# A hybrid decoder layer on eight cores: other order of small transfers, half sums on VectorE, last store from ScalarE

## The chip, the cores and the metric

The kernel runs on all 8 cores of one Trainium2 chip. Each core computes 256 of the 2048 positions, with the 128 positions before them as a halo. Nothing is exchanged between cores. The time is device microseconds of the slowest core.

## The reference

One layer, in float32. x is (2048, 1024), w_in has 3328 columns in the eight parts below, w_out is (1024, 1024).

```python
xn = rms_norm(h, norm_g)
proj = jnp.einsum('bsd,de->bse', xn, w_in)
q, k, v, g_attn, b_gate, c_gate, h_in, g_conv = jnp.split(proj, offs, axis=-1)
q = partial_rope(q.reshape(B, S, N_Q_HEADS, HEAD_DIM), pos)
k = partial_rope(k.reshape(B, S, N_KV_HEADS, HEAD_DIM), pos)
attn = sliding_window_sink_attention(q, k, v, sinks)   # window 128, 8 query heads, 2 key heads
y_attn = attn * jax.nn.silu(g_attn)
y_conv = b_gate * causal_short_conv(c_gate * h_in, conv_w)   # width 3
y_conv = y_conv * jax.nn.silu(g_conv)
mix = jnp.concatenate([y_attn, y_conv], axis=-1)
h = h + jnp.einsum('bse,ed->bsd', mix, w_out)
return rms_norm(h, final_g)
```

## The kernel before

x lies transposed in SBUF, 8 depth tiles of 128 partitions by 384 positions (W = 384). Every product is made in three passes over numbers split into a high and a low part of type fp32r: high by high, low by high, high by low. ScalarE writes the high part (`x_hi`, `w_split[..., 0]`), VectorE the low part as a difference (`x_lo`, `w_split[..., 1]`).

The weights are 34 items of 128 x 1024 in the order of `ITEMS` (L56): K, V, Q0 to Q3, then the items of the gates and the convolution (G, H, C, B), the attention's gates (A), and eight of w_out (O). `w_raw` holds 8 of them, `w_split` 6.

The first six items (K, V, Q) are made by `first_products` (L1032), piece by piece as the transfers come: `PIECES` names for each piece the depth tiles k0 to k1 and the items j0 to j1. Pieces 0 and 1 are depth tile 0 (K and V, then Q), 2 and 3 depth tile 1, 4 and 5 tiles 2 and 3, 6 and 7 tiles 4 and 5, 8 to 10 the last two. K and V give 3 groups of three products per depth tile (into ps_t, ps_o, ps_proj), Q 2 groups into ps_s for each item range, twelve rows for two tiles. A piece that begins with item 0 also brings its tiles of x. For each piece ScalarE makes x_hi and the weights' high part (`split_piece`, L510), then VectorE x_lo and the low part (L723), then TensorE multiplies. All engines work in the order of the program.

SyncE's queue issues nearly all loads (L388 to L417): for each piece x's tiles (L390) and the weights (L392), behind piece 3 rope's table, the sinks, the taps and the bias of the halo (L395 to L398), then whole items; item j's load waits for the low part of item j - 8. `G_FIN_SLOT` and `ROWS_SLOT` say behind which load the final norm's weights and the rows of x for the residual are issued; the latter wait for q's and p's transposes. ScalarE's queue issues g_in (the first norm's weights, L640) and the weights of piece 1 (L642). The sinks, taps and bias share one semaphore, `consts_in`, on which VectorE waits in slot 5 and ScalarE before the first scores.

The first norm's sum of squares: ScalarE squares x in two halves (`square_half`), VectorE folds each half from 1536 to 768 to 384 columns (`add_squares`, L737), and TensorE sums over partitions by products with a column of ones, 3 tiles by 2 halves (`sums`, L1071), at the start of item 6. POOL takes the power (r), ScalarE applies r to K, V and Q; `spread_r` (L1080) turns r to a row, which ScalarE copies to r_all and r_half.

From item 6 on all engines follow a plan of slots written by hand: in slot s TensorE makes item s (`product`, 24 groups), ScalarE splits item s + `HI_AHEAD`, VectorE item s + `LO_AHEAD`, and the constants `..._SLOT` place the small steps: rope, turns of q and k, scores (`QK_SLOT`), turns of the probabilities, products with v, and the gates and taps by the item's place. `..._AT` is the depth step of the item ahead of which TensorE makes a step.

At the end the output is made in five parts (`PARTS`); VectorE adds the residual, ScalarE squares, POOL takes the power, VectorE finishes parts 0 and 2, ScalarE 1, 3 and 4, and SyncE stores all five in the order 0, 1, 3, 2, 4 (L415 to L423).

## Time and profile before

| | |
|---|---|
| median of 3 runs | 136.03 us (135.53 to 136.34) |
| the profiled execution's own time | 135.56 us |
| its span on the slowest core (core 0) | 134.0 us |
| spans of the eight cores | 134.0, 128.5, 132.4, 128.6, 129.1, 132.6, 128.8, 132.7 us |
| TensorE busy, core 0 | 119.2 us, 89% of the span |
| VectorE, ScalarE, POOL busy | 93.0, 86.1, 27.9 us |
| the chain that ended last | 82% TensorE, 7% the transfer of x |
| small transfers, from issue to landing | rope 48 KB 6.4 us, sinks 4 KB 5.8, taps 6 KB 6.4, bias 0.5 KB 7.7, g_in 4 KB 3.3 |

Times within a trace count from the first instruction of that core. In a timeline, "x3" at the end of a row is a count of like instructions in a run, and what stands in brackets is how long the engine was idle before it and who ended that. ACT is ScalarE, DVE VectorE, PE TensorE, PEld its weight load, SP SyncE; a q behind the name is the engine's sequencer, which issues transfers. PEclk is the granted clock of TensorE as a share of 2.4 GHz.

### The profile page before, as it was taken

How to read it: one execution, taken by the hardware profiler on the slowest of the kernel's cores; microseconds unless marked ns; L12 is line 12 of the kernel's file. 1: busy time of each engine (PE TensorE's matmuls, PEld its weight loads, DVE VectorE, ACT ScalarE, POOL GpSimd, SP SyncE). 2: the span in 40 equal slices, each digit the busy share in tenths (PEclk: the TensorE clock that was granted, in tenths of full speed). 3: DMA queues.
4: the chain of work that ended last, by engine and by line, in shares of the span. 5: the costliest groups of instructions: out<-in, count | busy, mean ns of one | idle time of the engine just before them, and what ended most of it. 6: DMA issues, size and time to landing. Idle time of an engine off the chain costs nothing.

```text
span 134.0 us, 2688 instructions; the slowest of 8 cores (128.5 to 134.0 us)
## 1 busy us (share of the span) xinstructions
PE 119.2 (89%) x828; PEld 111.5 (83%) x828; DVE 93.0 (69%) x168; ACT 86.1 (64%) x180; POOL 27.9 (21%) x39
## 2 busy tenths in 40 slices
PE   4796079999999999989999999999999999999910
PEld 4673079989899999989999999999999988888900
DVE  1432366891689489999879799699686889912660
ACT  3540589805779898745988798849989674102361
POOL 3000000000023101302007226944494000000530
PEclk9999757999999999999999999999999999999995
DMA  3748999409999981796134435500099500000044
GB/s 72 197 105 237 300 347 307 181 0 312 256 293 311 334 314 68 267 295 216 28 143 159 159 86 177 212 0 0 2 329 422 196 2 0 2 5 0 0 157 157
DMA packets 11055, 22.27 MB, mean 166 GB/s; under 512 B 1424, under 2 KB 6288, under 8 KB 11040
## 3 DMA queue, kind: packets, MB, share of 16 engines
q1 hardware_dynamic: 10368, 21.82, 49.0%
q10 hardware_dynamic: 672, 0.27, 0.7%
q8 instruction: 7, 0.11, 0.3%
q14 instruction: 8, 0.07, 0.2%
HBM read 21.04 MB, written 1.05 MB: 165 GB/s over the span
## 4 chain that ended last, share of the span: by engine, by line
PE 82%; DMA 7%; SPq 3%; DVE 2%; issue 2%; ACTq 1%; ACT 0%; POOLq 0%; DVEq 0%
PE ps_proj L1066 43%; PE ps_s L1172 8%; DMA x<-in_x_t 7%; PE ps_s L1044 6%; PE ps_t L1172 4%; PE ps_s L1134 3%; PE ps_o L1164 3%; PE ps_t L1044 2%; PE ps_r L1172 2%; PE ps_o L1172 2%; PE ps_proj L1044 2%; PE ps_o L1044 2%; PE ps_t L1149 1%; PE ps_r L1076 1%; SPq L392 1%
## 5 line engine op out<-in xcount | busy, mean ns | idle before, releaser
L1066 PE MATMUL ps_proj<-x_hi,w_split 128*128 128x256 f32 (+1 forms) x320 | 60.9, 285 | 0.0
L1066 PEld LDWEIGHTS ps_proj<-x_hi,w_split 128*128 128x128 f32 x320 | 50.8, 190 | 0.1
L1066 PE MATMUL ps_proj<-x_lo,w_split 128*128 128x256 f32 (+1 forms) x160 | 45.2, 282 | 0.0
L720 DVE TENSOR_TENSOR w_split<-w_raw,w_split 128x1024 fp32r<-128x1024 f32 x28 | 35.4, 1270 | 3.1 <-ACT w_split L508 2.7
L508 ACT ACTIVATE w_split<-w_raw 128x1024 fp32r<-128x1024 f32 x28 | 29.5, 1057 | 6.3 <-PE ps_proj L1044 5.5
L1066 PEld LDWEIGHTS ps_proj<-x_lo,w_split 128*128 128x128 f32 x160 | 30.5, 190 | 0.2
L733 DVE TENSOR_TENSOR w_split<-w_raw,w_split 128x512 fp32r<-128x512 f32 (+2 forms) x11 | 8.0, 738 | 4.4 <-ACT w_split L519 4.4
L728 DVE SCALAR_TENSOR_TENSOR x_lo<-x,g_in,x_hi 128x384 fp32r<-128x384 f32 x8 | 4.7, 615 | 9.0 <-ACT x_hi L516 9.0
L1044 PE MATMUL ps_s<-w_split,x_hi 128*128 128x512 f32 x32 | 10.2, 398 | 0.8 <-DVE w_split L733 0.8
L448 POOL TENSOR_TENSOR x<-x,r_all 128x256 f32<-128x256 f32 x4 | 4.7, 1163 | 25.2 <-DVE x L845 25.2
L589 ACT ACTIVATE probs<-probs,neg_max 128x128 f32<-128x128 f32 x16 | 6.2, 391 | 4.8 <-DVE neg_max L896 4.8
L1172 PE MATMUL ps_s<-w_split,mix_hi 128*128 128x512 f32 x32 | 9.2, 394 | 0.0
L1044 PE MATMUL ps_t<-w_split,x_hi 128*128 128x256 f32 x16 | 3.9, 333 | 5.7 <-DVE w_split L733 5.6
L1044 PEld LDWEIGHTS ps_t<-w_split,x_hi 128*128 128x128 f32 x16 | 3.0, 222 | 7.0 <-issue 6.8
L516 ACT ACTIVATE x_hi<-x,g_in 128x384 fp32r<-128x384 f32 x8 | 4.6, 609 | 6.5 <-DMA x<-in_x_t 5.6
L519 ACT ACTIVATE w_split<-w_raw 128x512 fp32r<-128x512 f32 (+2 forms) x11 | 7.1, 661 | 2.3 <-DMA w_raw<-in_w_items 2.3
L440 POOL TENSOR_TENSOR r<-mean_eps,minus_half 128x3 f32<-128x3 f32 x1 | 0.9, 866 | 34.6 <-DVE mean_eps L747 34.6
L1044 PEld LDWEIGHTS ps_s<-w_split,x_hi 128*128 128x128 f32 x32 | 5.9, 196 | 1.9 <-issue 1.0
L695 ACT ACTIVATE q_st<-q_rows 128x512 fp32r<-128x512 f32 x2 | 1.3, 632 | 9.5 <-DVE q_rows L985 9.5
L1172 PEld LDWEIGHTS ps_s<-w_split,mix_hi 128*128 128x128 f32 x32 | 5.6, 188 | 0.9
L1044 PE MATMUL ps_s<-w_split,x_lo 128*128 128x512 f32 x16 | 6.2, 390 | 0.0
L1172 PE MATMUL ps_t<-w_split,mix_hi 128*128 128x512 f32 x16 | 5.8, 392 | 0.0
(147 smaller groups left out, 225.6 us busy)
## 6 DMA issues: line engine op xcount, KB each, us to landing
w_raw<-in_w_items SPq DMA_DIRECT2D x30, 512.0 KB, 7.4
w_raw<-in_w_items SPq DMA_DIRECT2D x6, 256.0 KB, 9.0
x<-in_x_t SPq DMA_DIRECT2D x3, 384.0 KB, 9.5
x<-in_g_final SPq DMA_DIRECT2D x1, 512.0 KB, 7.2
q_rows<-in_x_own SPq DMA_DIRECT2D x1, 512.0 KB, 4.4
probs<-in_x_own SPq DMA_DIRECT2D x1, 512.0 KB, 4.8
out<-q_rows SPq DMA_DIRECT2D x2, 256.0 KB, 2.2
x<-in_x_t SPq DMA_DIRECT2D x2, 192.0 KB, 4.0
```

Of the source, the lines that this page charges most:

```text
L448: pool.tensor_tensor(tile, tile, r_all[:, HALO:], ALU.mult).then_inc(y_scaled, 1)
L508: act.activation(w_split[:, j % SPLIT, 0], w_raw[:, j % RAW], ACT.Copy).then_inc(w_hi, 1)
L516: act.activation(x_hi[:, k], x[:, k], ACT.Copy, scale=g_in[:, k:k + 1])\
L519: act.activation(w_split[:, j0:j1, 0, rows], w_raw[:, j0:j1, rows], ACT.Copy)\
L589: act.activation(probs[:, un % 2, i], probs[:, un % 2, i], ACT.Exp, bias=neg_max[:, un, i:i + 1], scale=SCALE, accum_out=row_sum[:, un, i: ...
L720: dve.tensor_tensor(w_split[:, j % SPLIT, 1], w_raw[:, j % RAW], w_split[:, j % SPLIT, 0].bitcast(F32), ALU.subtract).then_inc(w_lo, 1)
L728: dve.scalar_tensor_tensor(x_lo[:, k], x[:, k], g_in[:, k:k + 1], x_hi[:, k].bitcast(F32), ALU.mult, ALU.subtract)\
L733: dve.tensor_tensor(w_split[:, j0:j1, 1, rows], w_raw[:, j0:j1, rows], w_split[:, j0:j1, 0, rows].bitcast(F32), ALU.subtract)\
L1044: mm = pe.matmul(dst, (x_hi, x_lo)[v][:, k, b * P:(b + 1) * P], w_split[:, j0:j1, w, k * P:(k + 1) * P], start=k == 0 and n == 0, stop=k = ...
L1066: mm = pe.matmul(bank(j), w_split[:, j % SPLIT, w, k * P:(k + 1) * P], (x_hi, x_lo)[v][:, k, W - n:], start=k == 0 and i == 0, stop=k == K ...
L1134: mm = pe.matmul(ps_s[:, i // 2, (i % 2) * 2 * P:(i % 2 + 1) * 2 * P], q_st[:, g * GROUP + i, b * P:(b + 1) * P], k_st[:, 2 * g + part, b ...
L1172: return pe.matmul(ps_out[i], (mix_hi, mix_lo)[v][:, ITEMS[j][1], b * P:(b + 1) * P], w_split[:, j % SPLIT, w, c0:c1], start=first, stop=last)
```

## The change

SyncE no longer issues x's first tile, ScalarE does, ahead of g_in; SyncE issues piece 1's weights. Rope's table goes out behind the last piece, taps, sinks and bias behind load 7, each with a semaphore of its own; VectorE waits for the sinks in slot 8, ScalarE for the taps before its first tap and for the bias before the first scores. VectorE adds the two folded halves (768 columns), then folds to 384, and TensorE's sums are 3 products. ScalarE issues the store of part 4. The order of the items changes in a few places (G2 ahead of H1 and G1, H3 ahead of B1, O0 ahead of O4, O5 ahead of O7), ScalarE's splits run 4 items ahead, and several steps move by a slot or so.

```diff
-ITEMS = [..., ('C', 0), ('G', 1), ('H', 1), ('C', 1), ('G', 2), ('H', 2), ('B', 0), ('C', 2), ('B', 1), ('H', 3), ('C', 3), ..., ('O', 4), ('O', 0), ('O', 1), ('O', 6), ('O', 2), ('O', 3), ('O', 7), ('O', 5)]
+ITEMS = [..., ('C', 0), ('G', 2), ('H', 1), ('G', 1), ('C', 1), ('H', 2), ('B', 0), ('C', 2), ('H', 3), ('B', 1), ('C', 3), ..., ('O', 0), ('O', 4), ('O', 1), ('O', 6), ('O', 2), ('O', 3), ('O', 5), ('O', 7)]
-HI_AHEAD = 5
+HI_AHEAD = 4
-SQUARE_SLOT = [1, 2]
+SQUARE_SLOT = [2, 3]
-SPREAD_SLOT = 6
-SPREAD_AT = 5
-R_SLOT = 6
+SPREAD_SLOT = 7
+SPREAD_AT = 4
+R_SLOT = 7
-K_OUT_SLOT = 5
-V_HIGH_SLOT = 5
+K_OUT_SLOT = 6
+V_HIGH_SLOT = 6
-V_LOW_SLOT = 7
-K_ROPE_SLOT = 6
-Q_ROPE_SLOT = [7, 8]
-K_TURN_SLOT = 9
-Q_TURN_SLOT = [8, 11]
-QK_TURN_AT = 3
-K_HIGH_SLOT = 9
-Q_HIGH_SLOT = [8, 11]
+V_LOW_SLOT = 6
+K_ROPE_SLOT = 7
+Q_ROPE_SLOT = [8, 9]
+K_TURN_SLOT = 8
+Q_TURN_SLOT = [9, 11]
+QK_TURN_AT = 2
+K_HIGH_SLOT = 8
+Q_HIGH_SLOT = [9, 12]
-K_SPREAD_SLOT = 10
+K_SPREAD_SLOT = 12
-TURN_SLOT = [15, 18, 19, 22]
+TURN_SLOT = [15, 17, 19, 22]
-ROWS_SLOT = 28
-G_FIN_SLOT = 21
+ROWS_SLOT = 30
+G_FIN_SLOT = 25
+SINK_SLOT = 8
-ROPE_AFTER = 3
+ROPE_AFTER = 10
...
             for i, (k0, k1, j0, j1) in enumerate(PIECES):
                 rows = slice(k0 * P, k1 * P)
-                if j0 == 0:
+                if j0 == 0 and i:
                     sp.dma_start(x[:, k0:k1], x_t[:, k0:k1]).then_inc(x_piece_in[i], 16)
-                if i != 1:
-                    sp.dma_start(w_raw[:, j0:j1, rows], ...)
+                sp.dma_start(w_raw[:, j0:j1, rows], ...)
                 if i == ROPE_AFTER:
                     sp.dma_start(rope_raw, rope[0:ROT_DIM]).then_inc(rope_in, 16)
-                    sp.dma_start(sink[:, :], sinks.partition_broadcast(P)).then_inc(consts_in, 16)
-                    sp.dma_start(taps[:, :, :], taps_t).then_inc(consts_in, 16)
-                    sp.dma_start(before_bias[:, :], halo_bias).then_inc(consts_in, 16)
             for j in range(FIRST, RAW):
                 load_w(j)
+            sp.dma_start(taps[:, :, :], taps_t).then_inc(taps_in, 16)
+            sp.dma_start(sink[:, :], sinks.partition_broadcast(P)).then_inc(sinks_in, 16)
+            sp.dma_start(before_bias[:, :], halo_bias).then_inc(bias_in, 16)
...
-            for i in (0, 1, 3, 2, 4):
+            for i in (0, 1, 3, 2):
...
+            act.dma_start(x[:, 0:1], x_t[:, 0:1]).then_inc(x_piece_in[0], 16)
             act.dma_start(g_in[:, :], g_in_t).then_inc(g_in_in, 16)
-            k0, k1, j0, j1 = PIECES[1]
-            act.dma_start(w_raw[:, j0:j1, k0 * P:k1 * P], ...)
...
             finish(4)
+            b, c0, c1 = PARTS[4]
+            act.wait_ge(act_finished, 3)
+            act.dma_start(out[b, :, c0:c1], h[b][:, c0:c1]).then_inc(stored, 16)
...
             def add_squares(i):
                 dve.wait_ge(half_squared, i + 1)
-                dve.tensor_tensor(squares[i][:, 0:2 * W], squares[i][:, 0:2 * W], squares[i][:, 2 * W:], ALU.add)
-                dve.wait_ge(half_folded, i + 1)
-                dve.tensor_tensor(square_sums[:, i], squares[i][:, 0:W], squares[i][:, W:2 * W], ALU.add)
+                low, high = squares[i][:, 0:2 * W], squares[i][:, 2 * W:]
+                dve.tensor_tensor(low, low, high, ALU.add).then_inc(squares_folded, 1)
+            def add_halves():
+                a, b = (half[:, 0:2 * W] for half in squares)
+                dve.wait_ge(squares_folded, 2)
+                dve.tensor_tensor(b, a, b, ALU.add).then_inc(squares_folded, 1)
+                dve.wait_ge(squares_folded, 3)
+                dve.tensor_tensor(square_sums, b[:, 0:W], b[:, W:], ALU.add).then_inc(squares_added, 1)
...
             def sums():
-                pe.wait_ge(half_added, 2)
+                pe.wait_ge(squares_added, 1)
                 for b in range(TILES):
-                    for i in range(2):
-                        mm = pe.matmul(sums_of[:, b:b + 1], square_sums[:, i, b * P:(b + 1) * P], ones[:, :],
-                                       start=i == 0, stop=i == 1)
+                    mm = pe.matmul(sums_of[:, b:b + 1], square_sums[:, b * P:(b + 1) * P], ones[:, :],
+                                   start=True, stop=True)
```

## Rows read from the trace of the kernel before

**Rows 1.** List of cores: span and mean granted clock of TensorE.

```profile
core 0: 134.0 us, clock 0.963
...
core 4: 129.1 us, clock 0.991
```

**Rows 2.** Timeline, matmuls of core 0: start, duration, engine, line, [idle before <- who].

```profile
6.42 0.47 PE L1044 MATMUL ps_t<-w_split,x_hi 128*128 128x256 f32 x2 [0.95 <-DVE w_split L733]
...
17.62 0.77 PE L1044 MATMUL ps_t<-w_split,x_hi 128*128 128x256 f32 x2 [4.68 <-DVE w_split L733]
```

**Rows 3.** The same timeline of core 3, then core 4 (two rows).

```profile
13.23 0.48 PE L1044 MATMUL ps_t<-w_split,x_hi 128*128 128x256 f32 x2 [0.43 <-DVE w_split L733]
...
7.06 0.77 PE L1044 MATMUL ps_t<-w_split,x_hi 128*128 128x256 f32 x2 [1.11 <-DVE w_split L733]
...
16.60 0.70 PE L1044 MATMUL ps_s<-w_split,x_hi 128*128 128x512 f32 x2 [0.61 <-DVE w_split L733]
```

**Rows 4.** Windows, core 0 (four), core 3 (one); last: PEclk, DMA share, GB/s.

```profile
8.00:9.00 1.00, 1.00 (x5) 0.56 (x3) 0.76 (x2) 0.42 (x1) 0.00 (x0) 1.00 0.26 59
9.00:10.00 1.00, 0.89 (x7) 0.81 (x7) 0.00 (x0) 0.37 (x1) 0.00 (x0) 1.00 0.09 12
10.00:11.00 1.00, 0.53 (x5) 0.32 (x3) 0.64 (x1) 0.26 (x1) 0.00 (x0) 1.00 0.60 185
...
16.00:17.00 1.00, 0.00 (x0) 0.00 (x0) 1.00 (x3) 0.57 (x1) 0.00 (x0) 0.50 1.02 341
...
8.00:9.00 1.00, 0.72 (x3) 0.66 (x4) 0.88 (x3) 0.35 (x1) 0.00 (x0) 1.00 1.12 234
```

**Rows 5.** Timeline, ScalarE of core 0 (three rows), then core 3.

```profile
4.47 0.62 ACT L516 ACTIVATE x_hi<-x,g_in 128x384 fp32r<-128x384 f32 x1 [0.93 <-DMA g_in<-in_g_in_t]
...
9.63 0.63 ACT L519 ACTIVATE w_split<-w_raw 128x512 fp32r<-128x512 f32 x1 [1.19 <-DMA w_raw<-in_w_items]
14.82 1.12 ACT L516 ACTIVATE x_hi<-x,g_in 128x384 fp32r<-128x384 f32 x2 [4.56 <-DMA x<-in_x_t]
...
10.47 0.62 ACT L516 ACTIVATE x_hi<-x,g_in 128x384 fp32r<-128x384 f32 x1 [0.34 <-DMA x<-in_x_t]
```

**Rows 6.** Timeline, SyncE's issues on core 0: start, time that the issue took.

```profile
3.45 0.50 SPq L395 DMA_DIRECT2D u<-in_rope  x1
...
5.42 0.43 SPq L390 DMA_DIRECT2D x<-in_x_t  x1
...
12.51 4.46 SPq L392 DMA_DIRECT2D w_raw<-in_w_items  x3
```

**Rows 7.** Page, part 6: transfers by issue, KB each, median us to landing.

```profile
x<-in_x_t SPq DMA_DIRECT2D x3, 384.0 KB, 9.5
...
taps<-in_taps_t SPq DMA_DIRECT2D x1, 6.0 KB, 6.4
before_bias<-in_halo_bias SPq DMA_DIRECT2D x1, 0.5 KB, 7.7
```

**Rows 8.** Chain that ended last, core 0: start, duration, groups of first products.

```profile
20.52 0.64 PE ps_o L1044 x3
...
26.42 0.36 PE ps_proj L1044 x3
26.78 2.75 PE ps_s L1044 x12
```

**Rows 9.** Chain, core 0: turn of rope, sums, idle before scores; timeline, ScalarE core 3.

```profile
34.42 0.47 PE ps_proj L1093 x6
34.89 1.43 PE ps_r L1076 x12
...
58.05 0.35 issue
...
35.93 0.53 ACT L684 ACTIVATE r_all<-ps_r 128x384 f32<-128x384 f32 x1
```

**Rows 10.** Groups by line and form, VectorE: an add of 768 columns.

```profile
L739 DVE TENSOR_TENSOR attn_o<-attn_o 128x768 f32<-128x768 f32 x1 | 1.0, 951 | 0.0
```

**Rows 11.** Timeline, SyncE's last three stores on core 0.

```profile
130.72 1.31 SPq L422 DMA_DIRECT2D out<-probs  x3
```

More of the change, by code:

```diff
@@ L125 @@
 assert K_OUT_SLOT <= V_HIGH_SLOT and SQUARE_SLOT[0] <= SQUARE_SLOT[1] and Q_ROPE_SLOT[0] >= K_ROPE_SLOT
-ROWS_SLOT = 28
-G_FIN_SLOT = 21
+assert all("C" not in (a[0], b[0]) or a[0] != b[0] for a, b in zip(ITEMS, ITEMS[1:]))
+TH = 4
+assert all(ITEMS.index((kind, n)) < ITEMS.index((kind, n + 1)) for kind in "HCB" for n in range(3))
+APPLIED = [ITEMS.index(i) + 2 if i[0] == "A" else ITEMS.index(("B", i[1])) + 1 for i in GATES]
+assert all(at <= ITEMS.index(later) for at, later in zip(APPLIED, GATES[TH:]))
+ROWS_SLOT = 30
+G_FIN_SLOT = 25
+SINK_SLOT = 8
+assert SINK_SLOT < QK_SLOT[0]
 WARM_UP = 12
-TH = 4
 STEPS_ROPE = 4
-ROPE_AFTER = 3
+ROPE_AFTER = 10
 HALF = ROT_DIM // 2
@@ L250, in hybrid_layer @@
         g_in_in = sem("g_in_in")
-        consts_in = sem("consts_in")
+        taps_in = sem("taps_in")
+        sinks_in = sem("sinks_in")
+        bias_in = sem("bias_in")
         rope_in = sem("rope_in")
@@ L271, in hybrid_layer @@
         half_squared = sem("half_squared")
-        half_folded = sem("half_folded")
-        half_added = sem("half_added")
+        squares_folded = sem("squares_folded")
+        squares_added = sem("squares_added")
         r_half_done = sem("r_half_done")
@@ L388, in _ @@
                 rows = slice(k0 * P, k1 * P)
-                if j0 == 0:
+                if j0 == 0 and i:
                     sp.dma_start(x[:, k0:k1], x_t[:, k0:k1]).then_inc(x_piece_in[i], 16)
-                if i != 1:
-                    sp.dma_start(w_raw[:, j0:j1, rows], w_items[j0:j1, :, rows].rearrange("j p c -> p j c"))\
-                        .then_inc(w_piece_in[i], 16)
+                sp.dma_start(w_raw[:, j0:j1, rows], w_items[j0:j1, :, rows].rearrange("j p c -> p j c"))\
+                    .then_inc(w_piece_in[i], 16)
                 if i == ROPE_AFTER:
                     sp.dma_start(rope_raw, rope[0:ROT_DIM]).then_inc(rope_in, 16)
-                    sp.dma_start(sink[:, :], sinks.partition_broadcast(P)).then_inc(consts_in, 16)
-                    sp.dma_start(taps[:, :, :], taps_t).then_inc(consts_in, 16)
-                    sp.dma_start(before_bias[:, :], halo_bias).then_inc(consts_in, 16)
             for j in range(FIRST, RAW):
                 load_w(j)
+            sp.dma_start(taps[:, :, :], taps_t).then_inc(taps_in, 16)
+            sp.dma_start(sink[:, :], sinks.partition_broadcast(P)).then_inc(sinks_in, 16)
+            sp.dma_start(before_bias[:, :], halo_bias).then_inc(bias_in, 16)
             for j in range(RAW, N):
@@ L580, in copy_before @@
                 if un % BLOCKS == 0:
-                    act.wait_ge(consts_in, 48)
+                    act.wait_ge(bias_in, 16)
                     act.activation(dst, scores, ACT.Identity, bias=before_bias[:, :]).then_inc(before_copied, 1)
@@ L625, in first_tap @@
                 act.wait_ge(conv_step, STEPS_CONV * n + 1)
+                if n == 0:
+                    act.wait_ge(taps_in, 16)
                 act.activation(y[:, MIX_TILE["B", n]], u[:, n, 0:T], ACT.Copy, scale=taps[:, 0, n:n + 1])\
@@ L738, in add_squares @@
                 dve.wait_ge(half_squared, i + 1)
-                dve.tensor_tensor(squares[i][:, 0:2 * W], squares[i][:, 0:2 * W], squares[i][:, 2 * W:], ALU.add)\
-                    .then_inc(half_folded, 1)
-                dve.wait_ge(half_folded, i + 1)
-                dve.tensor_tensor(square_sums[:, i], squares[i][:, 0:W], squares[i][:, W:2 * W], ALU.add)\
-                    .then_inc(half_added, 1)
+                low, high = squares[i][:, 0:2 * W], squares[i][:, 2 * W:]
[6 more added lines that the diff above has]
+                dve.tensor_tensor(square_sums, b[:, 0:W], b[:, W:], ALU.add).then_inc(squares_added, 1)
             def mean_square():
@@ L926, in _ @@
                         add_squares(i)
+                if s == SQUARE_SLOT[1]:
+                    add_halves()
                 if s == ROPE_TABLE_SLOT:
@@ L934, in _ @@
                     mean_square()
-                    dve.wait_ge(consts_in, 48)
+                if s == SINK_SLOT:
+                    dve.wait_ge(sinks_in, 16)
                     dve.tensor_scalar(neg_sink[:, :], sink[:, :], -1.0, None, ALU.mult).then_inc(sink_negated, 1)
```

6 lines of the change are left out of this document (2 added, 4 removed).

## The prediction

> **What bounds the kernel now.** I read the list of cores first: core 0 sets the span with 134.0 us, core 4 needs 129.1 [rows 1]. The eight fall into two groups, 0, 2, 5 and 7 at 132.4 to 134.0 and 1, 3, 4 and 6 at 128.5 to 129.1, one of each group among each two neighbours (0-1, 2-3, 4-5, 6-7). So the question is what separates them, and the timeline of TensorE's matmuls answers it. On core 0 the products of the first pieces begin at 6.42 and then stop: 4.68 us of idle end at 17.62, when the pieces of depth tiles 2 and 3 come (the fifth piece) [rows 2]. Core 3 makes the same restart at 13.23 after 0.43 us of idle [rows 3]. Behind the opening, TensorE has no gap on any core until the scores of the first unit, where 0.35 us is idle [rows 9], and none from there to its end. The time is therefore opening, plus TensorE's work, plus the end.
>
> Why core 0 restarts late: ScalarE there sits from the split of piece 3 (9.63) to the high part of x's tiles 2 and 3 (14.82), waiting for their transfer for 4.56 us; on core 3 the same wait is 0.34 us [rows 5]. The queue of transfers shows that this x transfer is issued at 5.42, behind rope's table, the sinks, the taps and the halo's bias, the first of which goes out at 3.45 [rows 6]: four issues, 1.97 us. And the windows of one microsecond show a hole: on core 0 the engines move 59 GB/s from 8 to 9, 12 from 9 to 10, and only then 185, while core 3 moves 234 from 8 to 9 [rows 4]. 59 KB + 12 KB is about what the four small transfers carry (48 + 4 + 6 + 0.5 KB), and the taps and the bias take 6.4 and 7.7 us to land for next to no bytes [rows 7]. Cores 2, 5 and 7 show the same hole from 8 to 10.5. I read it as: on these cores x's tiles stand behind the small transfers and wait until their packets are through.
>
> **The change, part by part.** All terms stand against the profiled execution: span 134.0, its run 135.56, so 1.56 us lie outside; the median of the runs, 136.03, is another 0.47 above.
>
> *The three small transfers behind load 7, rope's behind the last piece.* SyncE issues x's tiles 2 and 3 at 3.45 instead of 5.42, and everything behind them up to 1.97 us sooner. Transfer landing: on core 3, with no hole, it was 10.4 (x_hi starts on it at 10.47 [rows 5]), so now 8.4 to 10.4. ScalarE's order puts the split of piece 3 ahead of it, which starts at 9.63 on core 0 [rows 5], and x_hi can start half a microsecond later, at 10.1. From x_hi to TensorE's restart it is 2.80 us on core 0 (14.82 to 17.62) and 2.76 on core 3 (10.47 to 13.23) [rows 2, 3, 5]. So the restart comes at 12.9 instead of 17.62: 4.7 us. The bound on the small side is core 3's 13.23, 4.4.
> The clock goes with it. On core 0 the granted clock is 0.50 at 16 to 17, that is 1.2 of 2.4 GHz, after the idle stretch, and core 3 has 1.00 throughout [rows 4]. The first six groups of three products after the restart run at that level: 0.64 us each against 0.36 later [rows 8], five times 0.28, and about 0.4 on the first: 1.8 us. With an idle stretch of well under a microsecond, as on core 3, the level stays and this is given back. Together 6.5 us (5.8 to 7.0).
> What is late next: pieces 5 to 10. On core 3 they cost TensorE one more wait of 0.25, on core 4 0.61 [rows 3]; they are issued up to 2 us sooner now, so I put them at nothing, up to 0.3. Rope's table is needed by the turn behind the first products, which core 0 reaches at 34.42 [rows 9], 27.9 then. SyncE ends the last pieces' issues at 16.97 [rows 6], 15.0 then, and with the 9.5 us that x's tiles take to land [rows 7] rope is there by 25 even so. Taps, sinks and bias are needed later still, so their new waits (ScalarE's first tap, VectorE in slot 8, ScalarE's first scores) cost nothing while they land before 35 us. If the small packets make a hole again, behind load 7, it delays load 8, whose split has 2 us or more to spare.
>
> *ScalarE issues x's first tile, SyncE the first two weight pieces.* g_in's issue moves from 1.06 to about 1.49, behind x's tile on ScalarE's queue. ScalarE's first x_hi waited for g_in until 4.47 [rows 5], so the first product comes later by the 0.43 of one issue, or by more if g_in's 4 KB is held behind the tile. On core 0 this is hidden: 6.4 + 0.4 and four piece-products (two of three groups of 0.36, two of about 1.38, half of 2.75 [rows 8]: 4.9 us) end at 11.7, ahead of 12.9. On core 4 it isn't: its first product is at 7.06 and runs slowly (0.77 for the two that take core 0 0.47 [rows 2, 3]), so there it counts 0.4 and the gain of the opening is only the later wait of 0.61 and part of the rest, about 1.0 less 0.4.
> The Trainium skill, DMA: Bandwidth & Descriptors, section Issuing engines are not separate DMA queues, says that transfers of all issuing engines end on the same 16 engines, so that the second queue saves only issue time; by that rule this swap is worth at most one issue. The Trainium skill, DMA: Bandwidth & Descriptors, section Specifications, says that descriptors below 512 bytes are done as read-modify-write. Were that the whole of it, all eight cores would have the hole, and four don't (core 3 in [rows 4]), so by the trace it isn't the whole.
>
> *Half sums on VectorE.* TensorE's sums go from six products to three: the chain has 1.43 us for them [rows 9], on the path, so 0.72 is saved. VectorE adds one add of 768 columns (0.95 [rows 10]) and drops one of 384: at most 0.95 more, ahead of its split for item 6. On core 3 that split ended 0.5 us before it was needed and VectorE would now be about 0.4 later; I take 0, at most 0.5.
>
> *The new plan of items and slots, one split less ahead.* ScalarE's order around r stays (splits of 6 to 9, k, v, then 10 and 11, r_all); r's spread moves from item 6 to item 7, about 2.2 us later, but r_all was copied only at 35.93 [rows 9], behind splits, so it still isn't late. ScalarE splits four items ahead, still more than 8 us before use. In slot 8 ScalarE now waits for k's turn, and q's second rows, split 12 and the first tanh stand behind it; by the durations around it VectorE then idles about 1 us and TensorE not at all. The nearest margin is the first scores, which need q_lo of slot 12: I get it within 0.2 us of TensorE's arrival, so today's 0.35 stays. Bounds: -0.35 to +1.0. ROWS_SLOT 30 takes loads 29 and 30 out from behind the wait for p_turned; nothing waits for them today, so 0.
>
> *Last store from ScalarE.* SyncE issues the last three stores in 1.31 us from 130.72 [rows 11], one after the other; the third moves to ScalarE, which is done with its last activation while SyncE issues, and goes out beside SyncE's second. The last store starts 0.43 us sooner; both ends of it are 0.3 and 0.5.
>
> **Sum.** Core 0: 134.0 - 6.5 - 0.72 - 0.43 = 126.35. Core 4: 129.1 - 0.6 - 0.72 - 0.43 = 127.35. The slowest of the eight counts; core 4's share of gain is what I know least, so I take 126.9. With 1.56 and 0.47 that is 128.9; rounded to 128.8. With the bounds of the terms: 126.9 to 130.3.
>
> **The rivals.**
> *The hole stays* (it is a matter of which core of a pair is served, and of the time, not of the small packets). For it: four cores carry the same packets and have no hole, each the partner of one that has. Against it: the bytes in the hole are those of the small transfers, and behind it both partners move about 300 GB/s at once [rows 4]. Then x's tiles come 0 to 2 us sooner, the clock falls all the same: 134.0 - 1.0 - 0.72 - 0.43 = 131.85, so 133.9 (132.9 to 134.9).
> *The front waits for g_in.* Behind x's tile it may take as long as the taps behind the pieces, 6.4 us [rows 7] from 1.49, so 7.9, where ScalarE now starts at 4.47 [rows 5]. The first product is then at about 9.9, and TensorE's own work, 19.6 us for the first products, becomes the bound, with a slow start: 2 to 3 us on the forecast, 131.3.
> *The plan's waits.* Against this speaks that TensorE had no wait in it today, for it that margins of 0.2 us are read from one trace. A few waits: 1 to 3 us, 130.8.
> *Slower.* The same mechanism everywhere: with splits only four ahead and ScalarE's waits for TensorE in slots 8 and 9 standing before them, each of the 20 items from 6 to 25 would find its low part late. It gives away what the opening brings (7.1 us at the median) from 0.36 us per item; at 0.45 it is 138. VectorE and ScalarE are each busy well under the whole of that stretch, which speaks against it.
>
> **How the numbers follow.** Forecast 128.8: 0.66. Hole stays: 0.15. Front: 0.06. Plan's waits: 0.08. Slower: 0.05. The range takes the forecast's bounds and reaches over the two middle rivals: 126.6 to 131.9. A difference under 0.5% (0.7 us) could not be told from none; only the slower rival and none of the others comes near it: faster 0.93, within 0.02, slower 0.05.
>
> **What would show it.** Right: x's tiles 2 and 3 issued at about 3.45 and landed by 10 on all cores; no window under 100 GB/s from 8 to 10.5; TensorE's restart at 12.9 to 13.6 with clock 1.00; spans of the eight within 1.5 us; six rows instead of twelve for the sums; two stores on SyncE and one on ScalarE at the end. Wrong: a hole at the same time with the small transfers gone; a first product behind 7.5 us; idle of TensorE over 0.5 us from 30 to 100 us.

## The result, and the profile after

| | before | after |
|---|---|---|
| median | 135.78 us (135.09 to 136.34) | 131.90 us (131.82 to 132.18) |
| profiled execution, span of its slowest core | 135.56 us, 134.0 | 131.82 us, 130.3 |
| fastest and slowest span of the eight | 128.5, 134.0 | 128.4, 130.3 |

The ratio of after to before is 0.972 (95% interval 0.967 to 0.977). The forecast was 128.8 us: the sign was right, and 3.1 us of the gain didn't come. Here and below, ratios leave out executions in a slower state that some show, medians don't.

The list of cores (span, mean granted clock of TensorE) of the kernel after, beside [rows 1]:

```profile
core 0: 130.3 us, clock 0.985
core 1: 129.8 us, clock 0.973
core 2: 129.3 us, clock 0.982
core 3: 130.1 us, clock 0.971
core 4: 128.8 us, clock 0.994
core 5: 129.7 us, clock 0.988
core 6: 128.4 us, clock 0.972
core 7: 130.0 us, clock 0.990
```

The slow group is gone, but the fast group has hardly moved: 128.5 to 129.1 before, and nobody is under 128.4 now. So the change took away what the four slow cores suffered and added something for all: on cores 1, 3, 4 and 6, the spared ones of before, TensorE reached the turn of rope, the step behind the first products, at 28.6 to 29.3, and now reaches it at 29.5 to 30.9. TensorE's timeline of core 0 (start, duration, engine, line, operation, count, idle before and who ended it) shows both:

```profile
8.45 0.77 PE L1063 MATMUL ps_t<-w_split,x_hi 128*128 128x256 f32 x2 [2.49 <-DVE w_split L744]
...
10.51 1.05 PE L1063 MATMUL ps_s<-w_split,x_hi 128*128 128x512 f32 x2
...
15.16 0.62 PE L1063 MATMUL ps_s<-w_split,x_hi 128*128 128x512 f32 x2
...
15.85 0.40 PE L1063 MATMUL ps_t<-w_split,x_hi 128*128 128x256 f32 x2
...
18.46 0.70 PE L1063 MATMUL ps_s<-w_split,x_hi 128*128 128x512 f32 x2 [0.29 <-DVE w_split L744]
...
31.18 0.54 PE L1111 MATMUL ps_proj<-ident,u 16*128 16x16 f32 x6
```

The first product comes at 8.45 where it was 6.42 [rows 2], the products of depth tiles 2 and 3 at 15.85 where they were 17.62, and the turn of rope at 31.18 where it was 34.35. The 4.68 us of idle are gone. The two matmuls of 512 columns at 10.51 take 1.05 us, those at 15.16 take 0.62: the first products run slowly, as core 4's did before (0.77 for two against 0.47 [rows 2, 3]). Between its first product and the turn of rope TensorE of core 0 waits only once, for 0.29 us at 18.46. On core 3 it waits for 0.81 us in all, and on the other six cores the same trace shows no wait there. So in this kernel the opening is bound first by TensorE's late start and its slow first products. The transfers are close behind: the chain of core 0 runs over the weights of piece 5 and the wait at 18.46. ScalarE of core 0 says what the first product waits for (ACTq rows are its issues):

```profile
1.07 0.44 ACTq L650 DMA_DIRECT2D x<-in_x_t  x1
1.54 0.48 ACTq L651 DMA_DIRECT2D g_in<-in_g_in_t  x1
...
6.51 0.61 ACT L524 ACTIVATE x_hi<-x,g_in 128x384 fp32r<-128x384 f32 x1 [2.90 <-DMA g_in<-in_g_in_t]
...
12.44 1.12 ACT L524 ACTIVATE x_hi<-x,g_in 128x384 fp32r<-128x384 f32 x2 [0.93 <-DMA x<-in_x_t]
...
15.79 1.06 ACT L527 ACTIVATE w_split<-w_raw 128x1024 fp32r<-128x1024 f32 x1 [1.70 <-DMA w_raw<-in_w_items]
```

g_in, 4 KB, goes out behind x's tile and is there 5 us after its issue; x_hi starts on it at 6.51 instead of 4.47 [rows 5]. x's tiles 2 and 3 are used at 12.44, not at 10.1, and the weights behind them end a wait of 1.70 us at 15.79. Windows (last three columns: granted clock, DMA share, GB/s), three of core 0, then 8 to 13 us of core 0 and of core 2:

```profile
8.00:9.00 1.00, 0.55 (x2) 0.58 (x3) 1.00 (x3) 0.61 (x1) 0.00 (x0) 1.00 0.67 161
9.00:10.00 1.00, 1.00 (x7) 1.00 (x6) 0.76 (x2) 0.42 (x1) 0.00 (x0) 1.00 0.93 230
10.00:11.00 1.00, 1.00 (x6) 0.90 (x5) 0.03 (x1) 0.12 (x1) 0.00 (x0) 1.00 1.13 239
...
8.00:13.00 5.00, 4.55 (x15) 4.07 (x16) 2.48 (x5) 2.22 (x5) 0.00 (x0) 1.00 0.94 217
...
8.00:13.00 5.00, 4.32 (x18) 3.94 (x19) 4.20 (x9) 3.48 (x8) 0.00 (x0) 0.66 1.03 324
```

The hole of 59 and 12 GB/s [rows 4] is filled, but core 0 gets 217 GB/s over these five microseconds while core 2 gets 324. The DMA engines of core 0 show a mean share of 0.94: they are occupied, and move less. From 8 to 13 us, the slow cores of before had 126 to 153 GB/s (0, 2, 5, 7) and their partners 313 to 338; after, it is 217 to 248 on 0, 1, 3, 5 and 7, and 319 to 329 on 2, 4 and 6. In the first pair both are slow (217 and 224); why these two have less together than the others isn't explained by anything here.

The chain of core 0 (start, duration, what) behind the opening, beside [rows 9]:

```profile
31.25 0.47 PE ps_proj L1111 x6
31.72 0.76 PE ps_r L1094 x6
...
54.25 0.16 issue
```

Six rows of sums for twelve, 0.76 us for 1.43; the idle ahead of the first scores 0.16 for 0.35. From item 6 to TensorE's end all cores take 91.66 to 91.72 us, before 91.66 to 91.73: the new plan of slots costs and gives nothing. The last stores of core 0, SyncE's and then ScalarE's, beside [rows 11]:

```profile
126.92 0.81 SPq L430 DMA_DIRECT2D out<-probs  x2
...
127.32 0.39 ACTq L724 DMA_DIRECT2D out<-probs  x1
```

The ledger of core 0: opening 34.35 to 31.18, -3.17; sums -0.67; work behind them 0.0; end (from TensorE's end) 6.16 to 6.27, +0.11. Together -3.7, 134.0 to 130.3. The +0.11 at the end is less than the spread between cores: the end takes 6.13 to 6.64 us before and 6.01 to 6.49 after, 6.3 on the mean in both.

### The profile page after: what moved, and what is told of

The parts are those of the page before. It is cut to its first block, busy times and chain, and to the rows that moved or that the text cites. A ratio compares the mean times of both kernels' runs of the same rounds, so it can differ in the third digit from the quotient of the medians.

```text
span 130.3 us, 2677 instructions; the slowest of 8 cores (128.4 to 130.3 us)
## 1 busy us (share of the span) xinstructions
PE 119.1 (91%) x822; PEld 111.5 (86%) x822; DVE 92.9 (71%) x168; ACT 85.7 (66%) x180; POOL 29.0 (22%) x39
## 3 DMA queue, kind: packets, MB, share of 16 engines
HBM read 21.04 MB, written 1.05 MB: 170 GB/s over the span
## 4 chain that ended last, share of the span: by engine, by line
PE 81%; DMA 9%; SPq 2%; issue 2%; DVE 2%; ACT 1%; POOLq 0%; DVEq 0%; ACTq 0%
PE ps_proj L1085 44%; DMA w_raw<-in_w_items 9%; PE ps_s L1190 9%; PE ps_s L1063 7%; PE ps_t L1190 4%; PE ps_s L1152 3%; PE ps_o L1182 3%; PE ps_r L1190 2%; PE ps_o L1190 2%; SPq L400 2%; PE ps_t L1167 1%; PE ps_proj L1063 1%; PE ps_o L1063 1%; PE ps_t L1063 1%; DVE w_split L744 1%
## 5 line engine op out<-in xcount | busy, mean ns | idle before, releaser
L731 DVE TENSOR_TENSOR w_split<-w_raw,w_split 128x1024 fp32r<-128x1024 f32 x28 | 34.5, 1237 | 0.7 <-ACT w_split L516 0.5
L456 POOL TENSOR_TENSOR x<-x,r_all 128x256 f32<-128x256 f32 x4 | 5.5, 1380 | 30.2 <-DVE x L861 30.2
L1063 PE MATMUL ps_s<-w_split,x_hi 128*128 128x512 f32 x32 | 10.9, 424 | 0.3 <-DVE w_split L744 0.3
L448 POOL TENSOR_TENSOR r<-mean_eps,minus_half 128x3 f32<-128x3 f32 x1 | 1.7, 1742 | 30.7 <-DVE mean_eps L763 30.7
L1063 PE MATMUL ps_s<-w_split,x_lo 128*128 128x512 f32 x16 | 6.7, 419 | 0.0
L495 POOL TENSOR_TENSOR x<-q_rows,x 128x512 f32<-128x512 f32 x1 | 1.3, 1305 | 20.6 <-DVE q_rows L1004 20.6
## 6 DMA issues: line engine op xcount, KB each, us to landing
x<-in_x_t SPq DMA_DIRECT2D x3, 384.0 KB, 10.5
w_raw<-in_w_items SPq DMA_DIRECT2D x2, 128.0 KB, 5.3
```

The source lines that it names most:

```text
L456: pool.tensor_tensor(tile, tile, r_all[:, HALO:], ALU.mult).then_inc(y_scaled, 1)
L731: dve.tensor_tensor(w_split[:, j % SPLIT, 1], w_raw[:, j % RAW], w_split[:, j % SPLIT, 0].bitcast(F32), ALU.subtract).then_inc(w_lo, 1)
L1063: mm = pe.matmul(dst, (x_hi, x_lo)[v][:, k, b * P:(b + 1) * P], w_split[:, j0:j1, w, k * P:(k + 1) * P], start=k == 0 and n == 0, stop=k = ...
```

## The experiments

Two questions: what the hole was, and what holds the opening now. Each ratio is taken against the kernel before on the same chip, so the ratios compare and the medians less so.

**Only the small transfers deferred, in the kernel before.**

```diff
-ROPE_AFTER = 3
+ROPE_AFTER = 10
...
-                    sp.dma_start(sink[:, :], ...)   # and taps, before_bias
...
+            sp.dma_start(taps[:, :, :], taps_t).then_inc(consts_in, 16)   # behind load 7; and sink, before_bias
```

> The kernel before with one part of the change alone: rope's table behind the last piece, taps, sinks and bias behind load 7 (still one semaphore). Theory: the small transfers made the hole from 8 to 10.5 us on four cores. Then no window under 100 GB/s from 7 to 11 on any core, restart of TensorE at 12.9 to 14.5 with the clock at 1.00, and the time is 4 to 5.5 us under before, 130.3 to 131.8. Rival: the hole belongs to the time or to the neighbour core: it stays at 8 to 10.5 and the time falls by 1 us at most.

132.66 us, ratio 0.9825 (0.972 to 0.993); spans 128.0 to 130.8. By the ratios the deferral alone brings 2.4 of the 3.8 us (136 times 0.0175 and 0.028; the interval of the first is 1.0 to 3.8), less than I had expected, and the slowest span, 130.8, is 0.5 us above that of after, about what the sums are worth. The hole is gone: from 6 to 11 us no core has a microsecond under 132 GB/s. But the restart on the slower cores (1, 2, 4, 6) comes only at 15.6 to 15.9, though the first product is there at 6.1 to 7.0. On the others it comes at 13.3 to 14.0. TensorE of core 2:

```profile
15.94 0.47 PE L1044 MATMUL ps_t<-w_split,x_hi 128*128 128x256 f32 x2 [1.88 <-DVE w_split L733]
```

Core 2 moves 229 GB/s from 8 to 13 us here, and ScalarE starts on x's tiles 2 and 3 at 12.47 and on the weights behind them at 14.26, each time after a wait for the transfer. So with the small transfers gone and the first product early, the transfers alone hold the slower cores near 15.8.

**The small transfers put back behind piece 3, in the kernel after.**

```diff
-ROPE_AFTER = 10
+ROPE_AFTER = 3
...
+                    sp.dma_start(sink[:, :], ...)   # and taps, before_bias, as before
```

> The changed kernel with rope, sinks, taps and bias issued behind piece 3 again, as before. Theory: the hole comes back on four cores, restart at about 17 us and half clock: 2.5 to 4 us over the changed kernel, 134.4 to 136. Rival (the new order of the first transfers removed the hole): at most 1 us over it.

133.64 us, 0.9883 (0.982 to 0.995), by the ratios 2.2 us more than after (1.4 against its repetition below); slowest span 132.0, core 5. That is less than the 2.5 to 4 us expected. The hole is back on some cores, in windows of core 0 (three) and core 5 (two):

```profile
8.00:9.00 1.00, 0.16 (x1) 0.19 (x2) 1.00 (x3) 1.00 (x3) 0.00 (x0) 1.00 0.14 29
9.00:10.00 1.00, 1.00 (x10) 1.00 (x10) 1.00 (x3) 0.15 (x1) 0.00 (x0) 0.99 0.08 19
10.00:11.00 1.00, 1.00 (x5) 0.81 (x4) 0.05 (x1) 0.63 (x1) 0.00 (x0) 0.50 0.35 91
...
8.00:9.00 1.00, 0.89 (x4) 0.92 (x5) 1.00 (x3) 0.44 (x3) 0.00 (x0) 1.00 0.22 57
9.00:10.00 1.00, 1.00 (x7) 1.00 (x7) 0.61 (x2) 0.61 (x1) 0.00 (x0) 1.00 0.45 109
```

Core 5 then waits 2.06 us for the fifth piece and restarts at 17.86. On core 0 the deeper hole costs next to nothing: TensorE started at 8.84 there, reached the fifth piece at 15.83 after 0.29 us of idle, as in the kernel after, and the span is 130.3 in both.

**Only taps, sinks and bias deferred, rope left behind piece 3** (in the kernel before).

> The kernel before with taps, sinks and bias (10.5 KB in 4- to 48-byte rows) behind load 7 and rope's table left behind piece 3. If the three tiny ones make the hole: it is gone, time within 0.7 us of the run with all four deferred, 132 to 133.3. If rope's table shares in it or any issue time counts: a hole of half the size, 133.5 to 134.8.

134.39 us, 0.9826 (0.973 to 0.992), slowest span 132.9. Core 0's windows show a low rate sooner, and no hole from 8 on:

```profile
5.00:6.00 1.00, 0.95 (x3) 0.44 (x2) 0.95 (x2) 0.19 (x1) 0.00 (x0) 1.00 0.12 44
6.00:7.00 1.00, 0.78 (x6) 0.81 (x7) 0.00 (x0) 0.00 (x0) 0.00 (x0) 1.00 0.56 81
```

This early dip can't be put down to rope's table: with all four deferred core 0 also has 69 GB/s from 5 to 6. By the slowest spans it is a third to a half of the gain; by the ratio (0.9826 and 0.9825) it is all of it. So how much of the hole rope's table makes stays open; rope's 48 KB alone was not tried.

**g_in ahead of x's tile on ScalarE's queue**, in the kernel after.

```diff
-            act.dma_start(x[:, 0:1], x_t[:, 0:1]).then_inc(x_piece_in[0], 16)
             act.dma_start(g_in[:, :], g_in_t).then_inc(g_in_in, 16)
+            act.dma_start(x[:, 0:1], x_t[:, 0:1]).then_inc(x_piece_in[0], 16)
```

> The changed kernel with one swap: ScalarE issues g_in ahead of x's first tile. Theory: g_in landed at 6.4 us instead of 4.4 because it stood behind x's tile on ScalarE's queue, and this put every core's first product at 8.2 to 8.9 instead of 6.2 to 7.1. Then: g_in lands at 4.0 to 5.0, first product at 6.3 to 7.3, time 1.3 to 2 us below the changed kernel's, about 130.3. Rival: g_in is late because SyncE now fills the engines with 384 KB of weights from 1.06 on; then the swap gives under 0.5 us and g_in lands at 5.5 or later.

132.81 us, 0.9823 (0.975 to 0.990): no gain, so what I expected of it fell. The first product comes at 7.9 to 10.5 us over the cores, on most later than with g_in second: now x's tile is what is late. So this run doesn't show what an early first product is worth; the next one does.

**The opening issues of the kernel before**, in the kernel after.

```diff
-                if j0 == 0 and i:
+                if j0 == 0:
...
+                if i != 1:
...
-            act.dma_start(x[:, 0:1], ...)
             act.dma_start(g_in[:, :], ...)
+            act.dma_start(w_raw[...], ...)   # piece 1
```

> The changed kernel with the opening's issues as before: ScalarE g_in then piece 1's weights, SyncE x's first tile then piece 0's. Same theory: first product at 6.2 to 7.1, time 1.3 to 2.2 us below the changed kernel's, 129.7 to 130.6. If x's tile on ScalarE's queue had been good by itself, this is slower than the kernel with g_in first by 0.4 us or so; if the queue of x's tile doesn't matter, the two agree within 0.3.

132.92 us, 0.9821 (0.973 to 0.991). The first product is at 5.96 to 7.94, up to 2 us sooner, core 0's span falls to 127.6, and the slowest core, 7, still has 130.3. TensorE of core 7 in this run:

```profile
6.07 0.47 PE L1066 MATMUL ps_t<-w_split,x_hi 128*128 128x256 f32 x2 [0.57 <-DVE w_split L747]
8.80 0.70 PE L1066 MATMUL ps_s<-w_split,x_hi 128*128 128x512 f32 x2 [1.42 <-DVE w_split L747]
...
18.30 0.70 PE L1066 MATMUL ps_s<-w_split,x_hi 128*128 128x512 f32 x2 [0.50 <-DVE w_split L747]
```

It starts 2.4 us sooner than core 0 of after and waits six times, 4.5 us in all with the wait ahead of the first product; the same products that core 0 of after reaches at 18.46 it reaches at 18.30. What the early start gives, the transfers take back.

Because the two versions had been on different chips, both ran again on one chip:

> The kernel after as it is, on the same chip as the next run. 131.8 to 132.3 us.

> The kernel after with the opening issues of the kernel before, on eight cores, now beside the kernel after on one chip. On one core alone this swap back gains 1.8 us (125.6 against 127.4). Theory: on eight cores the slower core of a pair is bound by its transfers, so nothing is left of it: within 0.5 us of the kernel after. Rival: the swap itself helps on eight cores (one transfer fewer ahead of the pieces, both cores of a pair alike), and taking it back costs 1 us as the two medians so far have it (132.92 against 131.9).

After: 132.98 us, 0.9782 (0.974 to 0.982). With the old opening: 132.64, 0.9748 (0.970 to 0.980). No difference that can be told; the 1 us between the first two medians was not the swap's. The ratio of the kernel after was 0.972 on the first chip and 0.978 here, so the gain of the whole change is 3 to 4 us.

**Who takes the bandwidth.** Runs on four cores were to part neighbours from each other, by leaving every second core out:

```diff
-    r = run_bass_kernel_spmd(nc, cores, core_ids=list(range(CORES)))
+    r = run_bass_kernel_spmd(nc, [cores[c] for c in ids], core_ids=ids)   # ids 0, 2, 4, 6 or 0, 1, 2, 3
```

> The changed kernel, run on cores 0, 2, 4 and 6 alone; the four odd cores' positions are left out (their place in the output holds the even cores' rows). Theory N: of each two neighbours (0-1, 2-3, 4-5, 6-7) that load at once, one gets 200 to 240 GB/s from 8 to 13 us and the other 310 to 340, and the loser sets the time. Without neighbours all four are winners: 300 to 340 GB/s from 8 to 13, tiles 2 and 3 of x landed by 10.5, spans 126.5 to 129.0, the time 1.5 to 3 us under the changed kernel's. Rival B: the rate is limited by the core's own order and sizes of transfers, and which cores are slow is chance: some of the four show 200 to 240, slowest span 129.5 or more.

> The changed kernel on cores 0 to 3, two pairs of neighbours; the positions of the other four are left out. Theory N: one of 0 and 1, one of 2 and 3 gets about 220 GB/s from 8 to 13 as with eight cores, slowest span 129 to 130.5. Rival (the load of the whole chip counts): with half the cores all are quick, and it looks like the run on even cores.

> The kernel before on cores 0, 2, 4 and 6 alone, positions of the odd cores left out. It tells the causes of the hole apart. If the small transfers make it by themselves, it is there (under 60 GB/s from 8 to 10) on some of the four, spans 132 to 134. If it takes a neighbour that loads at the same time, all four look like the quick cores of before: no window under 150 GB/s from 7 to 11, spans 128 to 129.5.

132.01, 133.11 and (the kernel before) 135.94 us. From 8 to 13 us the four cores move 205, 321, 320, 239 GB/s with the one list and 216, 349, 197, 316 with the other: in both one of each two is slow. I had expected all four of the first list to be quick. The trace numbers the cores 0 to 3 in both, so it doesn't tell whether the neighbours were parted. If they weren't, these runs show only that four cores do what eight do; if they were, the partner that takes the bandwidth isn't the neighbour by number. The kernel before on the first list also missed what was expected of cores without neighbours: it has dips to 119 and 53 GB/s and spans of 131.1 to 133.8.

So the number of cores was cut further.

```diff
-    r = run_bass_kernel_spmd(nc, cores, core_ids=list(range(CORES)))
+    r = run_bass_kernel_spmd(nc, cores[:1], core_ids=[0])
```

> The kernel before on one core alone, the other seven cores' positions left out. Theory N (the hole is where small transfers stand while the neighbour takes the memory): no window under 100 GB/s from 8 to 10.5 us, TensorE restarts near 13.2 as on core 3 of the eight-core run, span 128.5 to 129. Rival (the hole belongs to the small transfers alone): 10 to 60 GB/s at 8 to 10 us again, restart at 16 or later, span 132 or more.

> The kernel after, run on one core alone; the positions that the other seven cores would compute are left out of the computation. Theory N (the slower core of each neighbour pair is bound by what its neighbour takes of the memory): alone the core moves over 300 GB/s in each stretch of 8 to 13 us, like the faster one of a pair in the kernel after (324 on core 2), against 215 to 240 on the slower; the item behind the opening starts at 30.7 or sooner and the span is 128.5 or less. Rival O (the rate is the core's own: row length, number of transfers in flight): 215 to 240 GB/s again, start near 32.3, span 130.

One core alone: before 128.84 us (128.42 and 129.27), after 128.97 (128.95 and 129.00). No gain of the change shows there. Before: the list of cores, a window from 8 to 13, and ScalarE's wait for x's tiles 2 and 3:

```profile
core 0: 126.9 us, clock 0.994
...
8.00:13.00 5.00, 4.34 (x28) 3.66 (x27) 2.51 (x5) 2.87 (x5) 0.00 (x0) 1.00 1.02 323
...
9.01 1.12 ACT L516 ACTIVATE x_hi<-x,g_in 128x384 fp32r<-128x384 f32 x2 [1.01 <-DMA x<-in_x_t]
```

After, TensorE's first products and the same window:

```profile
7.29 0.77 PE L1063 MATMUL ps_t<-w_split,x_hi 128*128 128x256 f32 x2 [1.39 <-DVE w_split L744]
...
8.00:13.00 5.00, 5.00 (x26) 4.49 (x25) 3.80 (x7) 3.91 (x8) 0.00 (x0) 1.00 1.06 369
```

The same small transfers in the same place make no hole from 8 on when nobody else runs: the lowest microsecond is 120 GB/s, from 6 to 7, and x's tiles wait 1.01 us instead of 4.56 [rows 5]. And the kernel after moves 369 GB/s where it has 217 on core 0 of eight.

Then two cores:

```diff
+    r = run_bass_kernel_spmd(nc, cores[:2], core_ids=[0, 1])
```

> The kernel before on two cores, six positions left out. Theory N: the hole (under 120 GB/s for a microsecond or more from 8 to 10.5) is back on one of the two, and its span is 131 to 134. Rival C: no hole, both spans near the 126.9 of one core.

> The kernel after on two cores, the other six positions left out. Theory N, contention within a neighbour pair: one of the two moves 215 to 240 GB/s from 8 to 13 us and the other 300 or more, as on eight and on four cores; span of the slower 129.5 to 130.5. Rival C, contention of the whole chip's cores: both move over 300 and both spans are 127 to 128, as on one core (127.4).

Before: 134.16 us on the mean of two executions, spans 133.4 and 130.6 in the profiled one, 131.8 and 131.7 in the other. A window of core 0, then two of core 1:

```profile
8.00:9.00 1.00, 1.00 (x6) 1.00 (x5) 0.61 (x2) 0.10 (x1) 0.00 (x0) 1.00 0.50 127
...
8.00:9.00 1.00, 1.00 (x6) 0.82 (x6) 0.69 (x2) 0.55 (x2) 0.00 (x0) 1.00 0.39 92
9.00:10.00 1.00, 1.00 (x7) 0.65 (x6) 0.26 (x1) 0.57 (x1) 0.00 (x0) 1.00 0.57 181
```

After: 131.58 us, spans 129.7 and 129.5, in the other execution 130.3 and 130.0. Core 0, then core 1:

```profile
8.00:13.00 5.00, 4.26 (x25) 3.34 (x24) 1.67 (x4) 2.12 (x4) 0.00 (x0) 1.00 0.97 210
...
8.00:13.00 5.00, 4.00 (x15) 3.67 (x16) 3.75 (x8) 3.51 (x7) 0.00 (x0) 0.66 1.08 341
```

One second core is enough for nearly all of the new picture: 210 against 341 GB/s, and 129.7 us where one core has 127.4 and eight have 130.3. Four cores move 1085 or 1078 GB/s in the same five microseconds and eight move 2120, about two and four times the 551 of two, so what is shared is shared by two, not by all. That the two are neighbours by number rests on the patterns above alone; in other executions both cores of a pair are slow (134.2 and 134.4 us on cores 0 and 1 of the kernel before), and two cores that are no neighbours were not shown to have run. The larger share doesn't make core 1 quick: its first product comes at 9.00, it never waits for a piece after that, and its span is 129.5. Core 0 has the smaller share, starts at 7.19, waits 2.7 us and ends at 129.7. For the kernel before, the second core gives 133.4 (and 131.8) of the 134.0, and the waits for the fifth piece are 4.14 and 2.58 us where one core alone has 0.66, though the dips are flatter than on eight (127 and 92 GB/s, not 12), so a part of the hole's depth stays open. The Trainium skill, HBM Reference, section Specifications (TRN2), says that the two cores of a pair share one memory stack of about 716 GB/s, and that with both streaming each gets about 358. The sharing agrees with these runs; an even split doesn't show in these five microseconds: the two had 210 + 341 = 551 GB/s, the one 1.6 times the other.

**The swap on one core alone** (the old opening in the kernel after).

> One core alone, the kernel after with the opening issues of the kernel before (g_in and the second weight piece from ScalarE, x and the first piece from SyncE); seven positions left out. If g_in's place behind x's tile is what costs the first product 1.37 us where no neighbour is (7.29 against 5.92), it starts near 5.9 here and the span is 126.0 to 126.4, 1 to 1.4 below the kernel after on one core and 0.5 to 0.9 below the kernel before on one core (half sums -0.67). Rival: the start is early and a wait at the fifth piece takes its place, span 127.2 or more.

127.21 us (127.14 to 127.30); list of cores, and the first product:

```profile
core 0: 125.6 us, clock 0.993
...
6.05 0.77 PE L1066 MATMUL ps_t<-w_split,x_hi 128*128 128x256 f32 x2
```

No wait of TensorE for a piece follows it, so on one core the change without the swap is worth 1.3 us by the traces (126.9 to 125.6: the turn of rope 27.14 to 26.81, sums 0.66, behind them 0.16, the end 0.15), and the swap costs 1.8 (125.6 to 127.4): 1.24 of them are the later first product (6.05 to 7.29), the rest slower first products. The 1.8 compares two chips, and its size is loose. The four executions without the swap lie at 125.6 and 125.7, but the same late opening, in the next experiment, has spans from 126.1 to 127.9 on the same chip as they, so the cost is 0.4 to 2.3 us. On eight cores no cost of it could be told.

**The last store back on SyncE, one core alone.**

```diff
-            for i in (0, 1, 3, 2):
+            for i in (0, 1, 3, 2, 4):
...
-            act.dma_start(out[b, :, c0:c1], h[b][:, c0:c1]).then_inc(stored, 16)
```

> One core alone, the kernel after with the last of the five stores back on SyncE; seven positions left out. As predicted for the change, the last store would start 0.43 us later and the span be 127.8 against 127.4. Rival: the end is set by how long the stores take to land together, and the span stays within 0.15 of 127.4.

Spans of 127.9, 127.9, 126.1 and 126.5 us in four runs, around the 127.4 of the version with ScalarE's store: by the time it is inconclusive. The traces say more. SyncE's and ScalarE's last issues, first with all on SyncE:

```profile
124.53 1.31 SPq L430 DMA_DIRECT2D out<-probs  x3
```

and with the last on ScalarE (the kernel after on one core):

```profile
124.21 0.81 SPq L430 DMA_DIRECT2D out<-probs  x2
...
124.62 0.39 ACTq L724 DMA_DIRECT2D out<-probs  x1
```

From TensorE's end (121.65 and 121.33) the last issue ends 4.19 and 3.69 us on, 0.50 sooner; from there to the end of the span it is 2.06 and 2.38, 0.32 later. 0.18 is left, in one trace of each.

**Can a wider first transfer beat both?** Depth tiles 0 and 1 in one transfer each, rows twice as long and three issues fewer, on the new opening and on the old (the constants that count pieces move with them, and in the new opening ScalarE issues both tiles of x).

```diff
-PIECES = [(0, 1, 0, 2), (0, 1, 2, 6), (1, 2, 0, 2), (1, 2, 2, 6), (2, 4, 0, 2), ...
+PIECES = [(0, 2, 0, 2), (0, 2, 2, 6), (2, 4, 0, 2), ...
```

> The kernel after with depth tiles 0 and 1 fetched together, as the later ones are: rows of twice the length, three transfers fewer. If bytes alone bound the slower core of a pair (my theory): the fifth piece of the kernel after lands at the same time, TensorE's start comes 0.5 to 1 us later since its first piece is twice as large, and the slowest core's span stays within 0.5 us of 130.3: 131.5 to 132.5 us. Rival (short rows and the number of issues hold the early rate down): over 250 GB/s on every core from 5 to 13, the item behind the opening starts 1 to 2 us sooner on the slowest core, 130 to 131 us.

> The same wide first pieces on the opening issues of the kernel before (g_in and the second weight piece from ScalarE, x and the first from SyncE). If bytes alone bound the slower core: 131.5 to 133, as with the swap undone alone (132.92). Rival (rows and issues): under 131, and sooner than the wide kernel by the 2 us that g_in behind x costs on the first product, as far as the first product is what is late.

135.10 us, 0.989 (0.976 to 1.003), and 133.12 us, 0.973 (0.967 to 0.979). Neither beats the kernel after. The first product of core 3 in the wide one:

```profile
12.08 0.77 PE L1063 MATMUL ps_t<-w_split,x_hi 128*128 128x256 f32 x2 [6.12 <-DVE w_split L744]
```

It comes 3.7 us later than on core 3 of after (8.35) where I had put 0.5 to 1. TensorE then works without a wait to the turn of rope at 34.47: 22.4 us, as long as on core 0 of after (22.7). Here the transfers are ahead, and the start of TensorE is the bound. So both bounds lie close together in the kernel after: a later start of TensorE costs at once, an earlier one brings nothing.

## Why the prediction was right or wrong

*The hole and what made it: right in kind, incomplete.* The small transfers make it (deferred alone -2.4 us, put back +2.2 or +1.4, by the ratios), but only where a second core loads too: none on one core. I had the sign of this in front of me, since one core of each pair was spared, and took it for evidence on which core suffers, not on what is left once the small transfers are gone. The step also equated the 71 KB moved in the two low microseconds with the 58.5 KB of the small transfers; cores 2 and 5 moved only 11 and 5 KB in theirs, so these sums tell nothing of what was moved.

*The restart at 12.9: this step failed*, on its own ground and by a second thing that was put as hidden. It came at 15.85, a gain of 1.77 us instead of 4.7. Three numbers in it were too small. The first product was put 0.4 us later and came 2.03 later (8.45). The first four pieces were put at 4.9 us, which is near what they take at full speed (5.2 on one core before, 5.92 to 11.10); here they took 7.4 without a wait (8.45 to 15.85). With these two alone TensorE reaches the fifth piece at 15.85, and the step "hidden on core 0" is wrong: the sum 6.4 + 0.4 + 4.9 should have been 8.45 + 7.4. And x's tiles, put at 8.4 to 10.4, were used at 12.44; with the 2.8 us from x_hi to the products that allows 15.2 at the best. For "landing" I took core 3's 10.47 [rows 5] less the earlier issue, and core 3 was the spared one of its pair, at 234 GB/s and more [rows 4].

*Which of the two was the cause* takes both traces and runs. Either alone is enough. With the old opening, where the first product is early, the transfers hold the slower cores: they restart at 15.6 to 15.9 when only the small transfers are deferred, and core 7 with the old opening waits 4.5 us and has 130.3. In the kernel after, TensorE's late start and slow first products reach the same point: core 0 waits 0.29 us in its opening and core 7 (130.0) not at all. That is why taking the late start away gains nothing on eight cores; what quicker transfers alone would gain there was not tried. The late start is the mechanism of the rival "the front waits for g_in", which had a chance of 0.06: ScalarE started at 6.51 instead of its 7.9, the first product came at 8.45 instead of its 9.9, TensorE's own work became the bound, and its 131.3 lies 0.6 us from the median. A first product behind 7.5 us, one of the signs of being wrong, came on all eight cores. On one core alone, where the transfers are quicker, the late start shows as a cost (1.8 us by the traces).

*Pieces 5 to 10 at nothing:* nearly, 0.29 us of idle at 18.46.

*The clock:* 1.8 us were to be given back; from the fifth piece to the turn of rope it is 16.73 us before and 15.33 after, 1.40, or 1.69 without the new 0.29 of idle. Right, but at the start 2.2 us are lost (7.4 us for the four pieces against 5.2 on one core; core 0 before took 5.7 for them without its waits). On core 0 the granted clock reads 1.00 there while the matmuls take 1.05 us against 0.62; on core 2 it reads 0.66 over 8 to 13, with two microseconds at 0.50. The durations are the surer sign. That the longer idle ahead of the first product makes them slow isn't shown: on core 1 of after the first two take 0.48 us behind 2.96 us of idle, and on core 5 of before they took 0.77 behind 0.21. Cores 0 and 4 of after start alike (8.45 and 8.46) and differ by how long they are slow: they reach the fifth piece at 15.85 and 14.74.

*Sums:* 0.72 predicted, 0.67 measured. *The plan:* 0 predicted, 0.0 measured, idle 0.16 for 0.35 ahead of the scores. *The last store:* -0.43 predicted, +0.11 on core 0. The issue did end 0.5 us sooner as the term says, but from its end to the end of the span it is 1.97 us before and 2.57 after. That the stores are slower because more of them land at a time is likely, not shown.

Core 0 was put at 126.35 and has 130.3: restart 2.93, clock 0.40, sums 0.05 and end 0.54 make 3.92 of the 3.95. Core 4, put at 127.35, has 128.8: its first product is 1.4 us later than before where 0.4 was put, and its turn of rope 0.2 later (29.32 to 29.53), so its opening gained nothing. The sum also took 126.9 for the slowest core although its own figure for core 4 was 127.35, 0.45 us more.

*The range* (126.6 to 131.9) ends on the measured median, and that is luck: the bounds of the terms, read from cores that had been spared, ended at 130.3, and only the two middle rivals stretched it to 131.9.

## What to carry to other kernels

When the cores of a program fall into two groups, here one of each pair by number, the quick cores are no model for the others once the particular trouble of those is removed: part of their speed may be taken from the partner. Run the kernel on one core and on two before pricing the opening; here that showed that 2.3 of the 2.9 us between one core and eight came with the second core (127.4, 129.7, 130.3), and that an edit worth 0.4 to 2.3 us alone is worth nothing that could be told in company. Read two bounds apart: when the first work starts, and when its pieces land. Count the waits between the first product and the end of the opening; where there are none, the start and the speed of the work are the bound, and pieces that land sooner gain nothing. An issue saved at the end counts only if the end of the span follows it.

## What was not expected of the hardware

- Two cores loading at once got uneven rates, 210 against 341 GB/s over 5 us with only these two at work, the DMA engines of both busy (0.97 and 1.08).
- 4 KB behind a 192 KB tile on the same issuing queue were used 5.0 us after the issue (1.54 to 6.51) on eight cores, 3.9 us (1.50 to 5.36) on one. Issued first, with the tile on the other queue, they were used at 3.9 to 5.4 (issued at 1.02 to 1.06).
- With four small transfers, 58.5 KB in all, ahead of x's tiles, four of eight loading cores spent two to three microseconds under 100 GB/s (core 2: 9, 2 and 44). With two cores it was one such microsecond (92), and a core alone had none under 120 GB/s from 3 us on.
- TensorE's first products took up to 1.7 times as long as later ones (1.05 against 0.62 us for two matmuls of 512 columns) while the granted clock read 1.00, and how long this lasted differed by over a microsecond between cores that started alike.
